# Expert stage of a two-layer diffusion trunk: TensorE's order cut from four pieces per expert into sixteen

**Trace summary.** One profiled execution on the slowest core, in us unless ns is written; L12 is line 12 of the kernel. 1 busy time (PEld: TensorE's weight loads), 2 busy tenths in 40 slices (PEclk: granted clock), 3 DMA queues, 4 the chain that ended last, 5 costly groups with the idle time before them and its releaser, 6 DMA issues. The chain is left out here.

```text
span 3606.6 us, 73861 instructions
## 1 busy us (share of the span) xinstructions
PE 2811.8 (78%) x32780; PEld 1887.9 (52%) x32780; DVE 1325.7 (37%) x2741; ACT 520.0 (14%) x990; POOL 693.5 (19%) x844
## 2 busy tenths in 40 slices
PE   4898875648585999999459988656585759999992
PEld 0455544538444666666205555455473446666661
DVE  0101668674533111111511016686754241111215
ACT  0102330121110000010101023402211101000001
POOL 0000907352120000000100018172421200000002
PEclk9999997769796999999779999877797879999996
DMA  8300000000143988897163000000003259988861
GB/s 336 119 24 35 1 9 2 7 2 3 55 168 139 373 340 330 340 353 291 47 286 125 18 34 1 9 3 7 2 3 125 98 208 355 348 341 345 332 247 63
DMA packets 68822, 534.06 MB, mean 148 GB/s; under 512 B 12656, under 2 KB 14512, under 8 KB 32144
## 3 DMA queue, kind: packets, MB, share of 16 engines
q1 hardware_dynamic: 65424, 518.75, 37.0%
q0 software_dynamic: 3072, 10.49, 1.1%
HBM read 520.43 MB, written 8.78 MB: 147 GB/s over the span
## 5 line engine op out<-in xcount | busy, mean ns | idle before, releaser
L2219 PEld LDWEIGHTS ps<-arena 128*64 128x64 f32 x16384 | 581.0, 138 | 106.1 <-issue 103.5
L2219 PE MATMUL ps<-arena 128*64 128x80 f32 x16384 | 602.2, 235 | 33.0 <-DVEq L2318 19.2
L2232 PE MATMUL ps<-arena 128*128 128x512 f32 (+1 forms) x1024 | 472.8, 606 | 5.4 <-ACT arena L2280 4.6
L497 PE MATMUL ps<-arena 128*128 128x128 f32 (+1 forms) x1088 | 298.1, 437 | 5.7 <-DVE arena L550 5.7
L2341 DVE TENSOR_TENSOR arena<-arena,ps 128x32 f32<-128x32 f32 (+1 forms) x192 | 45.1, 263 | 688.9 <-ACT arena L2288 688.9
L2232 PEld LDWEIGHTS ps<-arena 128*128 128x128 f32 (+1 forms) x1024 | 165.1, 171 | 222.2 <-issue 211.3
L497 PEld LDWEIGHTS ps<-arena 128*128 128x128 f32 x1088 | 165.4, 192 | 138.5 <-issue 132.4
L1999 POOL DMA_INDIRECT arena<-h_d,arena x32 | 39.8, 1243 | 1021.3 <-DVEq L2312 916.0
L2323 DVE TENSOR_TENSOR arena<-arena,ps 128x512 f32<-128x512 f32 x160 | 110.0, 687 | 274.8 <-PE ps L2246 219.3
L425 PE MATMUL ps<-arena,scT 128*2 128x512 f32 x384 | 97.5, 667 | 124.2 <-DMA arena<-in_ada_w 124.0
L2288 ACT ACTIVATE arena<-ps 128x160 f32<-128x160 f32 x128 | 38.9, 304 | 947.7 <-PE ps L2219 947.7
(11 more groups left out here) (332 smaller groups left out, 4136.0 us busy)
## 6 DMA issues: line engine op xcount, KB each, us to landing
arena<-in_ex_w SPq DMA_DIRECT2D x128, 2048.0 KB, 8.6
arena<-in_ex_w SPq DMA_DIRECT2D x128, 1024.0 KB, 7.7
arena<-in_ada_w SPq DMA_DIRECT2D x24, 2048.0 KB, 19.0
arena<-in_w_t SPq DMA_DIRECT2D x34, 512.0 KB, 3.3
arena<-in_w_out SPq DMA_DIRECT2D x4, 2048.0 KB, 10.4
arena<-in_w_tok SPq DMA_DIRECT2D x2, 3712.0 KB, 15.8
h_d<-x_sb SPq DMA_DIRECT2D x10, 512.0 KB
arena<-mod_d SPq DMA_DIRECT2D x8, 512.0 KB, 9.1
```

The costliest lines, as they stand in the source:

```text
L497: i = nc.tensor.matmul(ps[:, n % 8, 0:c1 - c0], ring[:, a % WRING, k, :], e.hT[:, k, c0:c1], start=k == 0, stop=k == KD - 1)
L2219: m = nc.tensor.matmul(gated(j)[c * 64:(c + 1) * 64, f, a, :], w13[:, j, a, k, f * P + c * 64:f * P + (c + 1) * 64], xT[:, x % 2, k, :], s ...
L2232: m = nc.tensor.matmul(ps[0:CAP if x % 2 == 0 else P, 4 + h, :], rows[x % 2][:, f, :], w2[:, (f // 2 + 2) % 4, f % 2, h * 512:(h + 1) * 51 ...
```

**Starting point.**

| | us |
|---|---|
| median of 3 runs | 3602.8 |
| lowest and highest | 3597.76, 3608.56 |
| the profiled execution | 3608.56 |
| its span, first to last instruction | 3606.6 |
| TensorE busy | 2811.8 (78%) |
| VectorE busy | 1325.7 (37%) |
| ScalarE busy | 520.0 (14%) |
| mean granted TensorE clock | 0.894 |

**Computes.**

```python
def _expert_choice(h, router, w1, w3, w2):
    cap = EC_FACTOR * (bsz * n_tok) // N_EXPERTS        # 64 latent, 16 context tokens
    aff = jax.nn.softmax((xf @ router), axis=-1)
    gate, idx = lax.top_k(aff.T, cap)
    xe = xf[idx]
    he = silu(xe @ w1) * (xe @ w3)                      # per expert, 1024 -> 1024
    ye = (he @ w2) * gate[..., None]                    # per expert, 1024 -> 1024
    y = zeros_like(xf).at[idx.reshape(-1)].add(ye)
```

**Patch.** TensorE's order is cut finer. A gate group is now one (j, f, a), 16 of the 64 matmuls of a quarter (32 records), so there are 16 groups per expert; `second` says how many projections follow each of them (0 to 2; none after groups 13, 14 and 15), and on odd x from 3 one scatter follows each of the first ten groups. The waits and the semaphore steps of `gate` stay at the first and the last group of a quarter. `turn_tokens` stays behind the second quarter (group 7). ScalarE does `results(x-1)` ahead of the fourth Silu instead of behind it. VectorE does up to three of a quarter's adds ahead of that quarter's multiply, the fourth behind it. SyncE's and GpSimd's code is untouched, and so is every instruction's shape and number.

```diff
-    spread = (slice(0, 2), slice(2, 5), slice(5, 8), slice(8, 10))
+    groups = [(j, f, a) for j in range(4) for f in range(2) for a in range(2)]
+    second = [0, 2, 3, 4, 5, 7, 8, 9, 10, 12, 13, 14, 15, 16, 16, 16, 16]
...
-            def gate(x, j):
-                pe.wait_ge(S[f"ld_e{j}"], l * (16 * NE) + (x * 16 + 16))
-                if j == 0:
-                    pe.wait_ge(S["xt_sb"], x + 1)
-                if 4 * x + j >= 2:
-                    pe.wait_ge(S["he"], 4 * x + j - 1)
-                for f in range(2):
-                    for a in range(2):
-                        for k in range(KD):
-                            for c in range(2):
-                                m = nc.tensor.matmul(...)
-                m.then_inc(S["h_ps"], 1)
+            def gate(x, g):
+                j, f, a = groups[g]
+                if f == 0 and a == 0:
+                    pe.wait_ge(S[f"ld_e{j}"], l * (16 * NE) + (x * 16 + 16))
+                    if j == 0:
+                        pe.wait_ge(S["xt_sb"], x + 1)
+                    if 4 * x + j >= 2:
+                        pe.wait_ge(S["he"], 4 * x + j - 1)
+                for k in range(KD):
+                    for c in range(2):
+                        m = nc.tensor.matmul(...)
+                if f == 1 and a == 1:
+                    m.then_inc(S["h_ps"], 1)
...
-                for j in range(4):
-                    gate(x, j)
+                for g in range(len(groups)):
+                    gate(x, g)
                     if x:
-                        for n in range(4 * j, 4 * j + 4):
+                        for n in range(second[g], second[g + 1]):
                             project(x - 1, n)
-                    if x % 2 and x >= 3:
-                        for k in range(NB)[spread[j]]:
-                            scatter(x // 2 - 1, k)
-                    if j == 1 and x + 1 < NE:
+                    if x % 2 and x >= 3 and g < NB:
+                        scatter(x // 2 - 1, g)
+                    if g == 7 and x + 1 < NE:
                         turn_tokens(x + 1)
...  ScalarE
                 for j in range(4):
+                    if j == 3 and x:
+                        results(x - 1)
                     act.wait_ge(S["h_ps"], 4 * x + j + 1)
...
-                if x:
-                    results(x - 1)
...  VectorE
                 for j in range(4):
+                    adds = range(4 * j, min(4 * j + 4, NB)) if b and x >= 3 else ()
+                    for k in adds[:3]:
+                        add(x // 2 - 1, k)
                     dve.wait_ge(S["hs"], 4 * x + j + 1)
...
-                    if b and x >= 3:
-                        for k in range(NB)[spread[j]]:
-                            add(x // 2 - 1, k)
+                    for k in adds[3:]:
+                        add(x // 2 - 1, k)
```

More of the change, by code:

```diff
@@ L2206, in turn_tokens @@
                 m.then_inc(S["xt_ps"], 1)
-            def gate(x, j):
-                pe.wait_ge(S[f"ld_e{j}"], l * (16 * NE) + (x * 16 + 16))
-                if j == 0:
-                    pe.wait_ge(S["xt_sb"], x + 1)
-                if 4 * x + j >= 2:
-                    pe.wait_ge(S["he"], 4 * x + j - 1)
-                for f in range(2):
-                    for a in range(2):
-                        for k in range(KD):
-                            for c in range(2):
-                                m = nc.tensor.matmul(gated(j)[c * 64:(c + 1) * 64, f, a, :],
-                                                     w13[:, j, a, k, f * P + c * 64:f * P + (c + 1) * 64],
-                                                     xT[:, x % 2, k, :], start=k == 0, stop=k == KD - 1)
-                m.then_inc(S["h_ps"], 1)
+            def gate(x, g):
[8 more added lines that the diff above has]
+                    for c in range(2):
+                        m = nc.tensor.matmul(gated(j)[c * 64:(c + 1) * 64, f, a, :],
+                                             w13[:, j, a, k, f * P + c * 64:f * P + (c + 1) * 64],
+                                             xT[:, x % 2, k, :], start=k == 0, stop=k == KD - 1)
+                if f == 1 and a == 1:
+                    m.then_inc(S["h_ps"], 1)
             def project(x, n):
```

**Forecast.** TensorE's own order was taken to bound the loop over the experts. Switches 89, scatters -5 and the end of the loop -8 sum to +76 us; 3602.8 + 76 = 3679 us, range 3645 to 3705.

**Effect.** Run time went up by 1.8%.

| | before | after |
|---|---|---|
| median, us | 3602.05 (4 runs) | 3669.57 (4 runs) |
| lowest and highest | 3597.76, 3608.56 | 3666.13, 3671.83 |
| span of the profiled execution | 3606.6 | 3666.5 |

The changed kernel is slower: 3669.57 / 3602.05, a ratio of 1.0181 with a 95% interval of 1.0164 to 1.0199. The forecast was 3679, and the range 3645 to 3705. By medians the change costs 67.5 us, between the two profiled executions 59.9; the one of before stood 6.5 us above its median.

What follows compares the result with a forecast made beforehand.

Steps and rivals of the forecast that it cites:

- What bounds the loop: Loop over the experts: TensorE sets the pace, busy 585.6 of 592.5 us in the first layer; weights wait for it.
- The switches, +89 us: Between gate and projection matmuls: 270 more round trips at 0.35 or 0.31 us each, +89 us.
- the first rival: Gate-projection switches add up to less, as short blocks overlap weight loads: 0.16 us a trip, 3633 us; chance 7%.
- The scatters, -5 us: Odd experts from x = 3: single scatters no longer wait for VectorE's add, 28 x 0.19 us saved, -5 us.
- The end of the loop, -8 us: Expert 15's first projection no longer waits for results(14), and the clock dip behind goes: 2 x (2.4 + 1.7) us saved.
- The second wait: End of the loop: TensorE's wait for results(15) stays; no size was given.
- What costs nothing: ScalarE, VectorE, GpSimd and SyncE: their moved work and releases stay covered, so TensorE isn't delayed; no cost.
- the "issue" waits: TensorE stops in the layer's loop with no wait the profile shows, 6.7 us; kept, give or take a few us.
- the rival on the other side: TensorE's loop: faster or no change, only savings stay, 3590 us, or 3583 if issue waits go too; chance 6%.
- Faster: TensorE's loop: switches cost nothing since mixed matmuls keep it fed, 3590 us or 3583; chance 6% including no change.
- Weights late: SyncE issuing 3 MB at once makes a gate or projection wait; 1 us per quarter gives 3799 us; chance 4%.
- the clock: 13 short drains per expert lower TensorE's granted clock; one 1.7 us fall in every expert gives 3730 us; chance 4%.

Runs made afterwards that it cites:

- experiments 1: Changed kernel (sixteen pieces) with the gate as one full-width matmul over 128 weight columns instead of two over 64: 3930.71 us, 1.092 of before.
- 2: Kernel before (four pieces per expert) with the gate as one full-width matmul over 128 weight columns: 3958.18 us, 1.0991 of before.
- 9: Changed kernel with projections and scatters also split into column halves (64 and 16 or 64 columns): 3829.49 us, 1.0629 of before.
- 3: Changed kernel with projections and scatters only behind every second gate group, 7 round trips per expert instead of 13: 3610.07 us, 1.0032 of before.
- Experiment 7: Kernel before with each scatter behind a projection instead of behind its quarter's last one: 3588.98 us, 0.9955 of before.
- experiment 4: Changed kernel with ScalarE's copies of the results put back behind the fourth Silu: 3721.85 us, 1.0335 of before.
- experiments 5: Kernel before with two blocks of eight projections per expert instead of four of four, scatters between projections, ScalarE's results ahead of the fourth Silu: 3613.92 us, 1.0025 of before.
- 6: Against the kernel before, one block of 16 projections per expert, scatters between them, turn_tokens behind it: 3685.51 us, 1.0219 of before.

**Why the prediction was right, and the step that missed.**

- **What bounds the loop.** Right: TensorE's order alone set the time; weights were never waited for, though the SyncE queue issued 3 MB at once as foreseen and landings went from a median of 7.8 us to 10.7:

```profile
DMA to landing us min/median/max: 7.6/10.7/13.7
```

- **The switches, +89 us.** Right in size and cause. 0.31 and 0.35 us are read off the changed kernel as off, 1.26 us per group as foreseen; gone with the change of mode (experiments 1, 2 and 9), in proportion to the number of trips (3). That edges so near each other might add up to less was the first rival; they added up in full. TensorEngine Tiling (Array Packing) of the Trainium skill, section "Key Properties", which the prediction cites, speaks of a drain at a change of tiling mode. The runs agree: they show the price going with the mode, though not the drain itself.
- **The scatters, -5 us.** The changed kernel's lone scatter takes 0.95 us with its edge to the gate (1347.21 - 1346.26, of which 0.09 is the edge), so nothing is waited for. Experiment 7 doesn't price it alone, since its issue waits changed too.
- **The end of the loop, -8 us.** Right: the wait is gone and so is the half-clock stretch behind it. The second wait stayed, at 2.15 us.
- **What costs nothing.** Right as covers go, and experiment 4 gives the price of one: 52 us if `results` stays where it was. The prediction gave ScalarE's order as harmless; it is more than that, it is needed.
- **The step that missed: the "issue" waits.** I kept them at what they were, give or take a few us, and had their end only as a part of the rival on the other side (7 us, a figure for one layer's loop). They fell from 14.4 us in both loops (13.6 at the gate, 0.8 at the projections) to 3.9 in the changed kernel, -10.5. The forecast minus this is 3668.5, the measured median 3669.6. That this fits to 1 us is partly luck: the two loops grew by 70.4 us, where 89 - 5 - 10.5 = 73.5 were due, and the profiled executions differ by 59.9, where the whole sum has 65.5. I had the mechanism in that rival but didn't follow it through: cutting the gate into shorter runs relieves it, as experiments 5 and 6 show from the other side.
- **The rivals.** "Faster" failed at the price of the trip, not at the supply of instructions. "Weights late" and "the clock" didn't appear: landings between 1200 and 1650 us stayed within 13.7 us, and the granted clock was 1.00 in both loops.

**What to carry over.**

Count how often TensorE changes between column-tiled and full-width matmuls before cutting an order finer, and read the price from starts, not from idle time: here 0.31 to 0.35 us for there and back, more than the wait that finer cutting removed. Make everything in a block the same tiling (a transposition between two gate groups is a trip too), and put what waits for VectorE between other wide matmuls, where it costs no trip. Cutting coarser has its own end: long runs of short matmuls beside a full DMA load run out of instructions.

**What the runs showed that I hadn't expected.**

- TensorE's instruction supply under weight traffic: 107.5 us of waits over two loops with gate runs of 512 records, none with an eighth of the traffic.
- Column halves of 64 and 16 columns don't run side by side: 1.92 us for what takes 0.86 in halves of 64 and 64.
- The full-width gate ran the whole first expert of each layer at half clock. Busy time by stretch in that sixteen-piece kernel, in the first expert and later, and in the changed kernel (half-width gate) in the first expert:

```profile
1138.00:1163.00 25.00, 25.00 (x120) 25.00 (x120) 0.32 (x1) 1.59 (x2) 0.00 (x0) 0.50 0.23 85
1300.00:1325.00 25.00, 25.00 (x157) 18.37 (x157) 6.34 (x16) 0.61 (x2) 1.28 (x1) 1.00 0.56 202
```
```profile
1142.00:1163.00 21.00, 19.24 (x483) 17.45 (x480) 3.19 (x10) 2.50 (x5) 1.27 (x1) 1.00 0.89 328
```

TensorE is as busy in the first stretch as in the second, but with full-width matmuls of 80 columns alone the granted clock stays at 0.50 (1.2 GHz), and with 512-wide ones among them it is 1.00 (2.4 GHz). The 256 records of the first expert and the first group of the next, at twice 0.107 us, are 272 x 0.107 x 2 = 58 us; that is most of what my level of 3850 to 3880 lacked. In the four-piece kernel the first projection comes 48 records later, 10 us more for both layers, which is part of the 27 us between the two. The half-width gate, also 80 columns wide and alone, stands at full clock in the same stretch. Why the two differ wasn't tried.
